# Window attention with sinks: one timetable of slots for all engines, fused logits, the sink as a last key column

**Profile.** One profiled execution on the slowest core, in us unless ns is written; L12 is line 12 of the kernel. 1 busy time (PEld: TensorE's weight loads), 2 busy tenths in 40 slices (PEclk: granted clock), 3 DMA queues, 4 the chain that ended last, 5 costly groups with the idle time before them and its releaser, 6 DMA issues.

```text
span 1579.2 us, 27535 instructions
## 1 busy us (share of the span) xinstructions
PE 1513.2 (96%) x11393; PEld 1420.7 (90%) x11393; DVE 951.8 (60%) x1303; ACT 549.7 (35%) x853; POOL 127.0 (8%) x115
## 2 busy tenths in 40 slices
PE   7999999999999899999999999998789999999997
PEld 7779978978987799999999998887689999999997
DVE  6547537436644788547636667564568844763763
ACT  5233133123223453323223254553445322322331
POOL 1000001001000110000000031441221000000001
PEclk9999999999999999999999999998999999999999
DMA  6346217216313223232231242111112223223123
GB/s 238 114 151 234 94 62 265 94 60 227 134 67 141 100 81 107 69 114 84 80 119 68 80 152 84 46 42 54 42 41 81 107 80 116 71 80 120 69 78 110
DMA packets 50152, 164.05 MB, mean 104 GB/s; under 512 B 5264, under 2 KB 6608, under 8 KB 50032
## 3 DMA queue, kind: packets, MB, share of 16 engines
q1 hardware_dynamic: 41888, 134.56, 24.3%
q0 software_dynamic: 6416, 24.93, 4.4%
q10 hardware_dynamic: 1760, 3.31, 0.6%
HBM read 141.35 MB, written 23.46 MB: 104 GB/s over the span
## 4 chain that ended last, share of the span: by engine, by line
PE 83%; DVE 8%; ACT 3%; issue 3%; POOL 1%; DMA 1%; ACTq 0%; DVEq 0%; POOLq 0%
PE ps L468 42%; PE ps L1165 13%; PE ps L482 7%; PE ps L1065 5%; PE ps L1354 3%; DVE arena L1444 2%; PE ps L1004 2%; PE ps L1013 1%; DVE w_lo L456 1%; PE ps L1035 1%; PE ps L491 1%; PE ps L1050 1%; PE ps L1021 1%; PE ps L1317 1%; PE ps L1345 1%
## 5 line engine op out<-in xcount | busy, mean ns | idle before, releaser
L451 ACT ACTIVATE w_hi<-w_raw 128x1024 fp32r<-128x1024 f32 x180 | 188.7, 1055 | 382.3 <-PE ps L468 221.9
L456 DVE TENSOR_TENSOR w_lo<-w_raw,w_hi 128x1024 fp32r<-128x1024 f32 x172 | 212.9, 1240 | 66.0 <-ACT w_hi L451 64.8
L468 PE MATMUL ps<-xg_hi,w_hi 128*128 128x272 f32 x1024 | 214.1, 290 | 8.6 <-DVE xg_lo L1450 7.8
L468 PE MATMUL ps<-pr_hi,w_hi 128*128 128x272 f32 x992 | 210.2, 291 | 8.3 <-DVE pr_lo L1444 4.6
L468 PE MATMUL ps<-xg_hi,w_lo 128*128 128x272 f32 x1024 | 212.4, 289 | 0.0
L468 PE MATMUL ps<-xg_lo,w_hi 128*128 128x272 f32 x1024 | 212.1, 289 | 0.0
L468 PE MATMUL ps<-pr_hi,w_lo 128*128 128x272 f32 x992 | 209.6, 290 | 0.0
L468 PE MATMUL ps<-pr_lo,w_hi 128*128 128x272 f32 x992 | 208.9, 290 | 0.0
L1444 DVE TENSOR_TENSOR x<-x,ps 128x544 f32<-128x544 f32 (+2 forms) x112 | 69.8, 636 | 185.0 <-PE ps L468 174.8
L468 PEld LDWEIGHTS ps<-xg_hi,w_hi 128*128 128x128 f32 x1024 | 161.8, 189 | 11.9 <-DVE w_lo L456 7.8
L468 PEld LDWEIGHTS ps<-pr_hi,w_hi 128*128 128x128 f32 x992 | 158.6, 190 | 10.3 <-DVE pr_lo L1444 5.8
(11 more groups left out here) (261 smaller groups left out, 2961.0 us busy)
## 6 DMA issues: line engine op xcount, KB each, us to landing
w_raw<-in_w SPq DMA_DIRECT2D x180, 512.0 KB, 3.5
arena<-in_w SPq DMA_DIRECT2D x40, 512.0 KB, 4.3
arena<-in_state SPq DMA_DIRECT2D x32, 512.0 KB, 4.8
out_st_s<-arena POOLq DMA_DIRECT2D x32, 512.0 KB, 4.2
x<-in_x ACTq DMA_DIRECT2D x4, 544.0 KB, 6.0
out_y<-x POOLq DMA_DIRECT2D x8, 272.0 KB, 2.3
out_st_p<-arena SPq DMA_DIRECT2D x4, 512.0 KB, 2.8
arena<-in_dec POOLq DMA_DIRECT2D x4, 256.0 KB, 2.9
```

What stands on the lines that cost most here:

```text
L451: nc.scalar.activation(w_hi[:, n.c % 4, :], w_raw[:, n.c % 2, :], ACT.Copy).then_inc(w_hi_done, 1)
L456: nc.vector.tensor_tensor(w_lo[:, n.c % 4, :], w_raw[:, n.c % 2, :], w_hi[:, n.c % 4, :].bitcast(F32), ALU.subtract).then_inc(w_lo_done, 1)
L468: last = pe.matmul(ps[:, 2 * bank_pair + s, 0:HT], w_of(w, k), xm[:, k, s * HT:(s + 1) * HT], start=(k == 0 and w == 0 and xi == 0), stop= ...
```

**Starting point.**

- median of 3 runs: 1580.5 us (1579.62 to 1585.46)
- profiled execution: 1581.01 us, span 1579.2 us
- TensorE busy: 1513.2 us (96%)
- VectorE busy: 951.8 us (60%)
- ScalarE busy: 549.7 us (35%)
- GpSimd busy: 127.0 us (8%)
- mean granted clock of TensorE: 0.983

**Task.**

```python
def _shared_kv(x, pos, ln_kv, w_kv, k_norm):
    B, L, _ = x.shape
    kv = _rms(x, ln_kv) @ w_kv
    dk = N_KV_HEADS * HEAD_DIM
    k = kv[..., :dk].reshape(B, L, N_KV_HEADS, HEAD_DIM)
    v = kv[..., dk:].reshape(B, L, N_KV_HEADS, HEAD_DIM)
    k = _rope(_rms(k, k_norm), pos)
    return k, v

def _sink_attend(q, k, v, mask, sink):
    s = jnp.einsum('...qhgd,...khd->...hgqk', q.astype(jnp.float32), k.astype(jnp.float32)) * (HEAD_DIM ** -0.5)
    s = jnp.where(mask, s, NEG_INF)
    sk = sink.astype(jnp.float32)[:, :, None, None]
    m = jnp.maximum(jnp.max(s, axis=-1, keepdims=True), sk)
    p = jnp.exp(s - m)
    denom = jnp.sum(p, axis=-1, keepdims=True) + jnp.exp(sk - m)
    o = jnp.einsum('...hgqk,...khd->...qhgd', p / denom, v.astype(jnp.float32))
    return o.astype(q.dtype)

def _window_layer(x, pos, kk, vv, mask, ln, w_q, q_norm, sink, w_o, banded):
    B, L, _ = x.shape
    q = (_rms(x, ln) @ w_q).reshape(B, L, N_HEADS, HEAD_DIM)
    q = _rope(_rms(q, q_norm), pos)
    ...
    o = _sink_attend(q, kk, vv, mask, sink.reshape(N_KV_HEADS, GROUP))
    return o.reshape(B, L, N_HEADS * HEAD_DIM) @ w_o
```

**Patch.**

- Each product half becomes eight slots (query) or four (output) of three matmuls, 224 slots in all. Tables give for each step of each unit the slot before which its engine issues it, engine by engine: no longer one half for all.
- Scores of twelve prompt units are issued in the query product; the sample unit is at position 12, and four prompt units follow.
- Factor, mask and the minimum of the negated logits are one instruction per key head (tensor_tensor_reduce, which starts from the negated sink). The negated sink is written as a 257th key column (265th for the sample unit), and so its exponential is part of the accumulated sum. The separate maximum, the difference to the sink, its exponential and the addition to the sum are gone; the scores' bank is now free after the fused instruction.
- The rotation of odd query pairs uses a second buffer (in space of xg_lo that is written later).
- The reciprocal in the key norm is done in two halves, in slots of their own, and the keys' scaling in a third.
- The four factors of the query norm are finished one by one (before, the last two together), and the banks of the last halves change their order. The load of the cached values waits for eight units' scores. The splits of the weights have slots of their own.

The loops of ScalarE, which are rewritten in the same way, and moved addresses are left out here.

```diff
-S_AT_POS = 8
+S_AT_POS = 12
...
-LAST_BANKS = (6, 7, 4, 5)
+LAST_BANKS = (4, 5, 6, 7)
...
-SCORES = {5: (0, 1), 8: (2, 3), 11: (4, 5), 13: (6, 7), H_A + 4: (8,), H_A + 6: (9, 10), H_B + 1: (11, 12), H_B + 4: (13, 14), H_C: (15, 16)}
-EXPS = {6: 0, 7: 1, 9: 2, 10: 3, 12: 4, 13: 5, 14: 6, 15: 7,
-        H_A + 5: 8, H_A + 7: 9, H_B + 1: 10, H_B + 2: 11, H_B + 3: 12, H_B + 5: 13, H_B + 6: 14, H_C + 1: 15, H_C + 2: 16}
-TURNS = {7: 0, 8: 1, 10: 2, 11: 3, 13: 4, 14: 5, 15: 6, H_A: 7,
-         H_A + 7: 8, H_B + 1: 9, H_B + 2: 10, H_B + 4: 11, H_B + 5: 12, H_B + 6: 13, H_B + 7: 14, H_C + 3: 15, H_C + 4: 16}
-SUMS = (4, 8, 12, H_A)
+
+SLOTS = 8 * H_A + 4 * (H_D - H_A)
+end_of = lambda h: 8 * (h + 1) if h < H_A else 8 * H_A + 4 * (h + 1 - H_A)
+HALF_AT = tuple(end_of(h) for h in range(H_D))
+SCORE_AT = (43, 56, 78, 97, 111, 125, 144, 151, 159)
+LOGIT_AT = (42, 47, 50, 58, 72, 81, 88, 102, 110, 112, 121, 135, 143, 148, 156, 167, 185)
+EXP_AT = (49, 50, 64, 74, 81, 94, 97, 110, 118, 123, 134, 139, 141, 158, 165, 182, 203)
+DEN_AT = (50, 55, 61, 73, 81, 95, 98, 110, 121, 126, 129, 142, 148, 160, 174, 184, 204)
+PROB_AT = (38, 41, 70, 73, 78, 97, 110, 116, 118, 132, 133, 145, 150, 153, 198, 209, 224)
+TURN_AT = (62, 69, 79, 87, 95, 104, 111, 125, 129, 133, 143, 150, 156, 171, 184, 194, 213)
+COPY_AT = (58, 68, 78, 82, 93, 103, 115, 124, 130, 138, 140, 148, 153, 172, 183, 185, 223)
+VALUE_AT = (65, 73, 83, 91, 98, 108, 120, 128, 132, 139, 147, 153, 157, 174, 189, 198, 217)
+OUT_AT = (62, 73, 81, 87, 97, 109, 121, 126, 135, 139, 141, 149, 159, 181, 185, 192, 224)
+REST_AT = (63, 68, 79, 87, 95, 107, 114, 126, 130, 137, 145, 153, 158, 181, 189, 205, 223)
+SUM_AT = (36, 67, 102, 132)
+MEANS_AT = (39, 60, 101, 135)
+ROOT_AT = (42, 67, 101, 137)
+FAC_AT = (42, 64, 109, 139)
+KEEP_AT = (72, 118, 125, 139)
+ROPE_AT = (31, 50, 113, 140)
+LATE_AT = (23, 30, 31, 42, 73, 89, 90, 120)
+HI_AT = (9, 9, 36, 47, 67, 83, 92, 114, 124, 136, 173, 174, 186, 212)
+LO_AT = (126, 147, 186, 190, 202, 212)
+KREC_AT = (15, 22)
+KNORM_AT = (27,)
+KROOT_AT = (5,)
+KOUT_AT = (40,)
+KOUT_COPY_AT = (43,)
+NEW_AT = (158,)
+PAIRS = ((0, 1), (2, 3), (4, 5), (6, 7), (8, 9), (10, 11), (12,), (13, 14), (15, 16))
+due = lambda table, t: [i for i, at in enumerate(table) if at == t]
...
-        xg_hi, xg_lo = sb("xg_hi", [P, KT, T], F32R), sb("xg_lo", [P, KT, T], F32R)
+        xg_hi = sb("xg_hi", [P, KT, T], F32R)
+        xg_lo_at = -(-nc.sbuf_base // 32) * 32
+        xg_lo = sb("xg_lo", [P, KT, T], F32R)
+        rt_odd = nc.alloc_sbuf_tensor_at("rt_odd", [P, 2, T], F32, offset=xg_lo_at + 4 * 6 * T)
...
+        rt_of = lambda j: rt_odd if j % 2 else rt
...
-        v_cache, S_s, pt_s = ar(A_VCACHE, B, 256), ar(A_SS_ATT, B // 2, 264), ar(A_PTS, B, P)
+        v_cache, S_s, pt_s = ar(A_VCACHE, B, 256), ar(A_SS_ATT, B // 2, 265), ar(A_PTS, B, P)
...
-        S_of = lambda n: ar(A_S + 1024 * (n % DEPTH), NKV, 256)
+        S_of = lambda n: ar(A_S + 4 * 257 * (n % DEPTH), NKV, 257)
...
             def turned_out(j):
                 gp.wait_ge(rope_parts, 4 * (j + 1))
-                nc.gpsimd.tensor_tensor(q_of(j)[:, 0, :], q_of(j)[:, 0, :], rt[:, 1, :], ALU.subtract)
-                nc.gpsimd.tensor_tensor(q_of(j)[:, 1, :], q_of(j)[:, 1, :], rt[:, 0, :], ALU.add).then_inc(rope_done, 1)
+                nc.gpsimd.tensor_tensor(q_of(j)[:, 0, :], q_of(j)[:, 0, :], rt_of(j)[:, 1, :], ALU.subtract)
+                nc.gpsimd.tensor_tensor(q_of(j)[:, 1, :], q_of(j)[:, 1, :], rt_of(j)[:, 0, :], ALU.add).then_inc(rope_done, 1)
 
             def probs(p):
-                n, (_, d, _) = unit_of(p), small_of(p)
+                n, (_, d) = unit_of(p), small_of(p)
                 den = small[:, d:d + 4]
...
-            for h in range(H_D):
-                if h in range(4, H_A + 1, 4):
-                    turned_out(h // 4 - 1)
-                if h < H_A and h % 2 == 0:
-                    late_split(N_ATT + 6 + h // 2)
-                if h in EXPS:
-                    probs(EXPS[h])
+            for t in range(SLOTS + 1):
+                for j in due(ROPE_AT, t):
+                    turned_out(j)
+                for i in due(LATE_AT, t):
+                    late_split(N_ATT + 6 + i)
+                for p in due(PROB_AT, t):
+                    probs(p)
...
             def exps(p):
-                n, (e, d, k) = unit_of(p), small_of(p)
+                n, (e, d) = unit_of(p), small_of(p)
                 act.wait_ge(att_max, p + 1)
-                nc.scalar.activation(small[:, k:k + 4], small[:, k:k + 4], ACT.Exp)
                 for j in range(4):
-                    S = S_s[:, j, :] if n is None else S_of(n)[:, j, first_key(n):256]
-                    last = nc.scalar.activation(S, S, ACT.Exp, bias=small[:, e + j:e + j + 1], accum_out=small[:, d + j:d + j + 1])
+                    S = S_s[:, j, :] if n is None else S_of(n)[:, j, first_key(n):257]
+                    last = nc.scalar.activation(S, S, ACT.Exp, bias=small[:, e + j:e + j + 1], scale=-1.0, accum_out=small[:, d + j:d + j + 1])
                 last.then_inc(att_exp, 1)
...
+            def kept_keys():
+                pe.wait_ge(k_ready, 1)
+                for a, t in ((0, tok(4)), (1, slice(0, NS_TOK))):
+                    for x_ in range(2):
+                        last = pe.transpose(ps[0:t.stop - t.start, 2 + a, x_ * P:x_ * P + P], k_of[:, x_, t], ident)
+                last.then_inc(kout_mm, 1)
+
+            def query_half(h, k):
                 i, s = h // 2, h % 2
                 n = N_ATT + 4 + i
-                if h == 0:
-                    pe.wait_ge(pg_lo_done, KT)
-                    pe.wait_ge(k_raw, 2)
-                if s == 0:
-                    pe.wait_ge(w_lo_done, n + 1)
-                pe.wait_ge(q_sq, max(h - 1, 0))
-                pe.wait_ge(rope_parts, max(h - 1, 0))
-                part(h % 2, s, n % 4, 0, pr, 0, range(0, 2), KT)
-                if h == 3:
-                    pe.wait_ge(k_ready, 1)
-                    for a, t in ((0, tok(4)), (1, slice(0, NS_TOK))):
-                        for x_ in range(2):
-                            last = pe.transpose(ps[0:t.stop - t.start, 2 + a, x_ * P:x_ * P + P], k_of[:, x_, t], ident)
-                    last.then_inc(kout_mm, 1)
-                if h in SCORES:
-                    scores(SCORES[h])
-                part(h % 2, s, n % 4, 0, pr, 0, range(2, 4), KT)
-                turn_of(h)
-                last = part(h % 2, s, n % 4, 0, pr, 0, range(4, 8), KT)
-                last.then_inc(blocks if h in ENDS_BLOCK else half_mm, 1)
-                if h in TURNS:
-                    values(TURNS[h])
-                if h in SUMS:
-                    square_sums(SUMS.index(h))
-
-            def out_block(h):
-                return N_ATT + 12 + (0 if h < H_C else 4) + (h - H_A) % KT // 2
-
-            def out_part(h, ks):
+                if k == 0:
+                    if h == 0:
+                        pe.wait_ge(pg_lo_done, KT)
+                        pe.wait_ge(k_raw, 2)
+                    if s == 0:
+                        pe.wait_ge(w_lo_done, n + 1)
+                    pe.wait_ge(q_sq, max(h - 1, 0))
+                    pe.wait_ge(rope_parts, max(h - 1, 0))
+                last = part(h % 2, s, n % 4, 0, pr, 0, (k,), KT)
+                if k == KT - 1:
+                    last.then_inc(blocks if h in ENDS_BLOCK else half_mm, 1)
+
+            def out_half(h, k):
+
                 m, s = (h - H_A) % KT, 0 if H_B <= h < H_D else 1
-                return part(h % 2 if h < H_D else LAST_BANKS[m % 4], s, out_block(h) % 4, (m % 2) * 512, xg, 0 if h < H_C else 4, ks, 4)
-
-            def bank_free(h):
-                if h - 2 < H_A:
-                    pe.wait_ge(q_sq, h - 1)
-                    pe.wait_ge(rope_parts, h - 1)
-                elif h < H_D:
-                    pe.wait_ge(x_free, h - 1 - H_A)
-                elif h >= H_D + 4:
-                    pe.wait_ge(x_done, KT + h - H_D - 3)
-
-            pe.wait_ge(w_lo_done, out_block(H_A) + 1)
-            for h in (H_A, H_A + 1):
-                bank_free(h)
-                out_part(h, range(0, 2))
-                if h == H_A:
-                    turn_of(h)
-            values(TURNS[H_A])
-            square_sums(SUMS.index(H_A))
-            pe.wait_ge(att_lo, 8)
-            for h in (H_A, H_A + 1):
-                out_part(h, range(2, 4)).then_inc(half_mm, 1)
-
-            for h in range(H_A + 2, H_D + KT):
-                if h % 2 == 0:
-                    pe.wait_ge(w_lo_done, out_block(h) + 1)
-                bank_free(h)
-                if h == H_B:
-                    pe.wait_ge(att_lo, S_AT_POS + 1)
-                if h == H_C:
-                    pe.wait_ge(att_lo, pos_of(13) + 1)
-                if h == H_D:
-                    pe.wait_ge(att_lo, N_POS)
-                out_part(h, range(0, 1))
-                if h in SCORES:
-                    scores(SCORES[h])
```

(240 more changed lines are left out.)

42 lines of the change are left out of this document (16 added, 26 removed).

**Outcome.**

| | before | after |
|---|---|---|
| median | 1582.98 us (1579.62 to 1585.49, 4 runs) | 1541.11 us (1537.29 to 1545.38, 4 runs) |
| profiled span | 1579.2 us | 1535.5 us |
| TensorE busy | 1513.2 us | 1496.5 us |
| VectorE busy | 951.8 us | 930.9 us |
| mean granted clock | 0.983 | 0.992 |

A forecast was written before the change was run, and what follows sets the result against it. TensorE was meant to be the limit, but idled 29.3 us around the two products. About 13 us of idle time plus some 5 us of clock gave 1580.5 - 18 = 1562.5, say 1562 us; range 1550 to 1576.

The forecast's parts named there:

- The main cause: TensorE idle 29.3 us from 960 to 1170 us, in the query and output products; 18 us expected back, clock included.
- About 13 of the 29.3 us of idle time go: Query and output products: about 13 us of TensorE's idle time go; key norm, first factors and hand-overs still cause waits.
- The clock gives back some 5 us: Query and output products: clock costs at most 17 us, partly in counted idle time; a fuller engine regains some 5 us.
- The wait for the rotation: Query rotation: TensorE waits 3.7 us, once; a second buffer frees the rotation from GpSimd.
- Twelve units beside the query product: Attention units: twelve beside the long query product leave four prompt units and the sample unit for the output product; unsized separately.
- The fused logits: Each unit's chain: fused form costs about the masked multiply's 0.42 us; the 1.22 us maximum and small operations go.
- The strongest way to the other side: Slots fix every engine's order; one late step holds all behind it, 26 us more on VectorE, about 1586 us; slower 0.07.

**Why the prediction was too small.**

**The main cause, which the prediction named and sized at less than half.** The kernel is faster because TensorE no longer stops between the query product and the end of the output product. It was idle 29.3 us there and is idle 2.3 us, and its busy time for the same matmuls fell from 177.4 to 162.3 us. Together that is 42.1 us, against a median that went from 1583.0 to 1541.1 us. Most of it comes from the slots that order each engine's steps. With the old timetable, but with the fused logits and the second rotation buffer, the kernel took 1569.9 us (the kernel before, timed beside it, 1582.1 us), so the slots bring 28.8 us and that part 12.1 us. With the slots and the old logits it took 1551.4 us. The slots are a bundle: the twelve units beside the query product, the key norm's reciprocal in halves, the factors one by one and the new bank order came with them.

**"About 13 of the 29.3 us of idle time go": mis-sized, 27.0 went.** The prediction kept some 16 us for waits that I took for unavoidable: the key norm, the first factors, and the hand-overs of transposes and values. They were in the main waits for the order, not for the work: the changed kernel with the old logits, and so with the old chain in full, was idle 7.9 us, and the changed kernel, whose chain is shorter by the maximum and three small operations, is idle 2.3 us. In the kernel before, the longest wait for GpSimd's probabilities was 3.96 us. That unit's exponentials and their sums were done at 1102.6 us and its reciprocal of 0.18 us ran at 1111.96, behind the next pair's mask and maximum on VectorE. GpSimd then ran 1.89 us and TensorE's transposes began 0.06 us later. The prediction read the rows of both units as the chain of one, in which the lateness of the reciprocal does not show. In the changed kernel the probabilities of a late unit were ready 2.6 us ahead of their transposes. Two of the four waits whose last releaser is GpSimd, 6.0 of 9.6 us, were in truth set by VectorE's order, two steps up; the other two were set by exponentials that came late on ScalarE.

**"The clock gives back some 5 us": mis-sized, 15.1 us in the profiled executions.** The prediction put an upper bound of 17 us on the clock's cost (120 us at 0.94 and 90 us at 0.89) and then discounted it to 5, as "part of it in idle time already counted". Only a little of it was: taken on TensorE's busy time alone, the same sum is 109.3 x 0.06 + 71.5 x 0.11 = 14.4 us. With the stage filled the clock was 0.98 and 1.00, and busy time fell by 15.1 us. In the kernel with one rotation buffer, with the same idle time left, it fell by 10.5 us, so the size of this term varies from one execution to the next. The sum should have let a wait that goes take its clock loss along; here 27 us of idle time were worth 38 to 42 us.

**The wait for the rotation was read wrongly.** The prediction listed the 3.7 us wait for the query rotation and had the second buffer free the rotation from GpSimd. With one buffer in the changed kernel the time was 1542.7 us, the same within the intervals, and with two buffers under the old timetable the 3.7 us stayed. VectorE's rows point to the key norm instead. Before:

```profile
977.64 3.54 DVE L1831 RECIPROCAL arena<-arena 128x544 f32<-128x544 f32 x1
...
981.21 2.50 DVE L1444 TENSOR_TENSOR arena<-arena,rstd 128x544 f32<-128x544 f32 x1
...
983.74 1.29 DVE L1444 TENSOR_TENSOR arena<-arena 128x1088 f32<-128x1088 f32 x1
984.95 1.72 DVE L1800 SCALAR_TENSOR_TENSOR arena<-ps,gain,arena 128x272 f32<-128x272 f32 x4
```

and after:

```profile
976.05 1.84 DVE L1842 RECIPROCAL arena<-arena 128x272 f32<-128x272 f32 x1
978.26 0.91 DVE L1811 SCALAR_TENSOR_TENSOR arena<-ps,gain,arena 128x272 f32<-128x272 f32 x2 [0.37 <-ACT arena L880]
979.09 1.84 DVE L1842 RECIPROCAL arena<-arena 128x272 f32<-128x272 f32 x1
981.29 0.91 DVE L1811 SCALAR_TENSOR_TENSOR arena<-ps,gain,arena 128x272 f32<-128x272 f32 x2 [0.36 <-ACT arena L880]
982.12 0.72 DVE L1455 TENSOR_TENSOR arena<-arena,rstd 128x544 f32<-128x544 f32 x1
```

The reciprocal and two multiplies kept the rotations (the SCALAR_TENSOR_TENSOR rows) off VectorE for over 7 us. Split in two, each half of 1.84 us fits between two rotations, and the wait is gone. No run put the key norm alone back, so this cause and its share are read from these rows and not measured.

**Twelve units beside the query product were the first reason given; they are the smaller one.** With slots for all steps but only eight units beside the query product the kernel took 1549.0 us: 20.9 of the slots' 28.8 us. The twelve units bring about 7.9 us, and the intervals of the two kernels still touch. How much the order counts is seen in a table for eight units in which ScalarE stood 5.8 us before a weight split, with a late unit's copy behind it: it took 1561.0 us, and moving three splits and one pair of units by a few slots gave 12 us back.

**The fused logits: right in kind.** Four fused instructions with their accumulator reads take 1.94 us where the masked multiply took 1.66 us, and 1.22 us of maximum and two small operations go. This is worth 12.1 us in the old timetable (with the second buffer) and 10.2 us in the new one; the new timetable's slack between scores and transposes (12 slots at the least) did not hide it. A maximum of the same length put beside the chain, in the changed kernel, took 1546.8 us, 5.7 us more. By the medians that is about half, for VectorE coming sooner to its next job, but the intervals overlap, and the division between load and chain is not settled.

**The strongest way to the other side did not come about.** The prediction gave a slower kernel, at about 1586 us, to one late step that holds all behind it, say a fused operation of twice the cost. A fused operation took 541 ns against 478 ns of the masked multiply, and TensorE's longest wait in the stage is 0.8 us. Such a step did turn up in an experiment, the weight split of the 1561.0 us above.

**What to carry to other kernels.**

When the limiting engine waits for a chain over several engines, follow the chain's last steps in the timeline and ask of each what stood before it in its engine's program order: here short steps behind long or unhurried ones (the next pair's mask and maximum, weight splits, a long reciprocal) made the longest waits (3.96, 3.73 and 3.7 us), and all three went with the new order. Price such idle time with its clock loss; here 27 us of idle time were worth 38 to 42 us. And after a timetable is changed, look for an engine that stands before a transfer with ready work behind it, since one such step and its neighbours cost 12 us here.

**What the runs showed of the hardware.**

A small copy on VectorE can be held by GpSimd. The sink's copy of 128x4 takes 0.14 us, but in the changed kernel it took 2.37 us at 1014.58, where GpSimd had begun a weight split 0.02 us earlier. VectorE and GpSimd in the timeline of the kernel after:

```profile
999.24 0.14 DVE L1904 COPY arena<-neg_sink 128x4 f32<-128x4 f32 x1
1014.58 2.37 DVE L1904 COPY arena<-neg_sink 128x4 f32<-128x4 f32 x1
```

```profile
1014.56 2.36 POOL L608 TENSOR_TENSOR w_lo<-w_raw,w_hi 128x1024 fp32r<-128x1024 f32 x1
```

The copy ends 0.03 us after the split. Five of the sixteen copies of this line took 0.33 to 2.37 us, each beside GpSimd, and the others 0.14 to 0.17 us. The multiply of the key norm shows the same, 2.50 us beside a split of GpSimd (980.75 to 983.13 us) and 0.72 us without one. The Trainium skill, page "SBUF — State Buffer", section "Who interferes with whom", says that the port pair which VectorE and GpSimd share is an exclusive lock, which a copy can need and a tensor_tensor with both inputs in SBUF contends for; by that rule, the rows agree.

TensorE's clock fell to the 1.2 GHz level for stretches within the stage before: it was 0.50 from 1095 to 1100 us, after five microseconds in which TensorE was busy 2.4, and 0.50 from 1114.2 to 1118 us, after 3.96 us without work. But it fell without idle time too. In the changed kernel it was 0.58 and 0.57 from 987 to 991 us, and by the profile TensorE had not stopped since the stage began; just before, it had run sixteen matmuls of 4 columns and four of 32, though the same small matmuls later in the stage were followed by no fall. In the kernel before it was 0.85 and 0.81 from 1040 to 1050 us, where TensorE was busy throughout. So filling the idle time does not by itself give the full clock. The changed kernel's four executions took 1537.3, 1538.1, 1545.4 and 1544.2 us at mean clocks of 0.992, 0.993, 0.988 and 0.985: the two faster ones have the higher clock.
